# The four chosen experts of a token marked by match_replace in place of a running count over equal logits

### Which function is being tuned?

```python
def moe(h, w_router, b_router, w_gate, b_gate, w_up, b_up, w_down, b_down):
    bsz, L, D = h.shape
    t = h.reshape(bsz * L, D)
    logits = t.astype(jnp.float32) @ w_router.astype(jnp.float32) + b_router.astype(jnp.float32)
    top_v, top_i = lax.top_k(logits, TOP_K)
    top_w = jax.nn.softmax(top_v, axis=-1)
    comb = jnp.sum(jax.nn.one_hot(top_i, N_EXPERTS, dtype=jnp.float32) * top_w[..., None], axis=1)
    comb = comb.astype(h.dtype)
    gate = jnp.einsum('td,edf->tef', t, w_gate) + b_gate
    up = jnp.einsum('td,edf->tef', t, w_up) + b_up
    gate = jnp.minimum(gate, SWIGLU_LIMIT)
    up = jnp.clip(up, -SWIGLU_LIMIT, SWIGLU_LIMIT)
    act = (up + 1.0) * gate * jax.nn.sigmoid(SWIGLU_ALPHA * gate) * comb[..., None]
    out = jnp.einsum('tef,efd->td', act, w_down) + comb @ b_down
    return out.reshape(bsz, L, D)
```

### What was edited?

The strict comparison with the fourth logit, the running count over the logits equal to it (five doubling steps of a copy and an add), and the operations that join the two are replaced. VectorE overwrites the last four of the eight maxima with 3.0e38, lets match_replace write a copy of the logits in which the first occurrence of each of the eight values is -3.0e38, and marks as chosen what is greater than its copy. The wait for the exponentials now stands behind mask_ready; the second buffer of the count is gone.

```diff
-        eq = [at(f"eq{i}", GA + 576 + 256 * i, [P, 2, NE]) for i in range(2)]
+        eq = [at("eq0", GA + 576, [P, 2, NE])]
@@
             for tau in range(2):
                 link(dve.max(m8[:, tau, :], lg[:, tau, :]))
             wide = lambda a: a.broadcast_to([P, 2, NE])
-            fourth = wide(m8[:, :, 3:4])
             tt(eq[0][:, :, :], lg[:, :, :], wide(m8[:, :, 0:1]), ALU.subtract)
             dve.sem_inc(sem("lmax_ready"), 1)
-            tt(gt[:, :, :], lg[:, :, :], fourth, ALU.is_gt)
+            link(dve.memset(m8[:, :, 4:8], 3.0e38))
+            for tau in range(2):
+                link(dve.match_replace(rank[:, tau, :], m8[:, tau, :], lg[:, tau, :], -3.0e38))
+            tt(gt[:, :, :], lg[:, :, :], rank[:, :, :], ALU.is_gt)
+            dve.sem_inc(sem("mask_ready"), 1)
+
             dve.wait_ge(sem("ex_ready"), 1)
-            tt(rank[:, :, :], lg[:, :, :], fourth, ALU.is_equal)
-            link(dve.tensor_copy(eq[0][:, :, :], rank[:, :, :]))
-            a_, b_ = eq
-            for sft in (1, 2, 4, 8, 16):
-                dve.tensor_copy(b_[:, :, 0:sft], a_[:, :, 0:sft])
-                tt(b_[:, :, sft:NE], a_[:, :, sft:NE], a_[:, :, 0:NE - sft], ALU.add)
-                a_, b_ = b_, a_
-            link(dve.tensor_reduce(r1c[:, 0:2], gt[:, :, :], AX.X, ALU.add))
-            tt(a_[:, :, :], a_[:, :, :], wide(r1c[:, 0:2].unsqueeze(2)), ALU.add)
-            link(dve.scalar_tensor_tensor(out=a_[:, :, :], in0=a_[:, :, :], scalar=4.0, in1=rank[:, :, :],
-                                          op0=ALU.is_le, op1=ALU.mult))
-            tt(gt[:, :, :], gt[:, :, :], a_[:, :, :], ALU.add)
-            dve.sem_inc(sem("mask_ready"), 1)
-
             tt(ex[:, :, :], ex[:, :, :], gt[:, :, :], ALU.mult)
```

### What does the profiler show before the change?

The page is one execution under the profiler, slowest core; times in us unless marked ns, Lnnn a source line. Parts: engine busy times, 40 slices in busy tenths (PEclk is TensorE's granted clock), DMA queues, the critical chain, the costliest instruction groups (busy, mean ns, idle before and its releaser), DMA issues.

```text
span 1132.7 us, 32667 instructions
## 1 busy us (share of the span) xinstructions
PE 922.4 (81%) x14118; PEld 550.1 (49%) x14119; DVE 337.3 (30%) x824; ACT 237.2 (21%) x395; POOL 22.0 (2%) x19
## 2 busy tenths in 40 slices
PE   3889599599997868997778879999866999686863
PEld 1557475355553535554444445555533555353531
DVE  7879922422221212221211112222211222111113
ACT  4353722211110101111111111111100111011101
POOL 2000012000000000000000000000000000000000
PEclk9999799699999999999998989999988999899986
DMA  9738998899999999999999999999999999999995
GB/s 381 310 150 345 331 352 367 334 425 426 426 425 426 427 426 426 427 426 428 426 428 426 426 426 426 426 426 426 426 426 426 426 426 427 426 425 425 426 427 167
DMA packets 41938, 451.59 MB, mean 399 GB/s; under 512 B 4426, under 2 KB 4938, under 8 KB 6362
## 3 DMA queue, kind: packets, MB, share of 16 engines
q1 hardware_dynamic: 41162, 450.28, 95.8%
q10 hardware_dynamic: 752, 0.97, 0.3%
HBM read 448.27 MB, written 2.18 MB: 398 GB/s over the span
## 4 chain that ended last, share of the span: by engine, by line
PE 45%; DMA 34%; DVE 11%; SPq 4%; issue 3%; ACT 3%; ACTq 1%; DVEq 0%
DMA ring<-in_w_down 33%; PE ps L940 20%; PE ps L971 12%; SPq L514 4%; PE ps L872 3%; PE ps L819 2%; PE ps L593 2%; ACT SC L548 2%; PE ps L806 1%; DVE acts L1554 1%; DVE upc L1550 1%; DVE actT L1558 1%; DVE upc L1547 1%; DVE prod L1247 1%; DVE ca L1247 1%
## 5 line engine op out<-in xcount | busy, mean ns | idle before, releaser
L940 PE MATMUL ps<-ring,XT 128*32 128x256 f32 x6528 | 400.8, 398 | 76.1 <-DMA ring<-in_w_gate 39.9
L940 PEld LDWEIGHTS ps<-ring,XT 128*32 128x32 f32 x6528 | 215.8, 114 | 226.7 <-DMA ring<-in_w_gate 47.3
L971 PE MATMUL ps<-ring,actT 128*32 128x256 f32 x3264 | 194.7, 389 | 32.7 <-DMA ring<-in_w_down 29.8
L971 PEld LDWEIGHTS ps<-ring,actT 128*32 128x32 f32 x3264 | 101.2, 111 | 112.2 <-DMA ring<-in_w_down 34.7
L1545 DVE TENSOR_SCALAR gcl<-ps 128x256 f32<-128x256 f32 x51 | 21.6, 424 | 272.7 <-PE ps L940 272.7
L1547 DVE TENSOR_SCALAR upc<-ps 128x256 f32<-128x256 f32 x51 | 21.6, 424 | 256.3 <-PE ps L940 256.3
L1220 ACT COPY selT<-ps 128x256 f32<-128x256 f32 x51 | 19.0, 372 | 336.8 <-PE ps L593 336.8
L1217 ACT ACT_TABLE_LOAD x51 | 65.4, 1283 | 3.2 <-DVEq L1508 2.3
L1217 ACT ACTIVATE sgm<-gcl 128x256 f32<-128x256 f32 x51 | 21.3, 417 | 212.0 <-DVE gcl L1545 212.0
L916 PE MATMUL ps<-ys,selT 32*128 32x256 f32 x832 | 63.0, 419 | 0.5 <-ACT ys L1222 0.5
L1222 ACT COPY ys<-ps 128x256 f32<-128x256 f32 x51 | 19.0, 372 | 209.9 <-PE ps L971 209.9
(11 more groups left out here) (254 smaller groups left out, 689.6 us busy)
## 6 DMA issues: line engine op xcount, KB each, us to landing
ring<-in_w_gate SPq DMA_DIRECT2D x64, 2048.0 KB, 30.2
ring<-in_w_up SPq DMA_DIRECT2D x64, 2048.0 KB, 35.8
ring<-in_w_down SPq DMA_DIRECT2D x64, 2048.0 KB, 39.5
ring<-in_w_ada SPq DMA_DIRECT2D x11, 2048.0 KB, 10.1
wout<-in_w_out SPq DMA_DIRECT2D x1, 4096.0 KB, 20.0
w<-in_w_in SPq DMA_DIRECT2D x2, 1536.0 KB, 21.6
wglu<-in_w_glu SPq DMA_DIRECT2D x1, 2304.0 KB, 11.8
spare<-in_w_ada SPq DMA_DIRECT2D x1, 2048.0 KB, 24.8
```

The lines of the kernel that those rows point to most:

```text
L940: ins = pe.matmul(out[32 * fq:32 * fq + 32, :], XT[:, k % 2, (k // 2) * 32:(k // 2) * 32 + 32], w(i)[:, k % 4, fq * QU:(fq + 1) * QU], sta ...
L971: ins = pe.matmul(pY[32 * dq:32 * dq + 32, :], actT[:, k % 2, (k // 2) * 32:(k // 2) * 32 + 32], w(i)[:, k % 4, dq * QU:(dq + 1) * QU], st ...
```

### What were the times without the change?

| | |
|---|---|
| time, median of 3 runs | 1133.61 us (1133.42 to 1134.82) |
| profiled execution, its own time | 1134.5 us |
| its span | 1132.7 us |
| busy: TensorE, VectorE, ScalarE, GpSimd | 922.4, 337.3, 237.2, 22.0 us |
| HBM read | 448.27 MB, 398 GB/s over the span |
| chain that ended last, by engine | PE 45%, DMA 34%, DVE 11%, SPq 4%, issue 3%, ACT 3% |

### What happened to the run time?

Run time stayed within half a per cent, down by 0.15%.

The changed kernel takes 1133.2 us (median of 20 runs, 1131.21 to 1135.12) against 1134.87 us before (20 runs, 1132.09 to 1137.34), a ratio of 0.9985 with an interval of 0.9978 to 0.9992: faster by 1.7 us, or 0.15%. Single runs of either kernel spread over 4 to 5 us, so the two profiled spans, 1132.7 and 1130.1 us, don't give the size of the gain.

A forecast was written before the change was run, and what follows sets the result against it. The prediction took the expert loop as bound by the weight stream at 425 to 428 GB/s; of 2.9 us cut, mending the dip (0.9 + 0.35 us) took 1.2 us off 1133.6, giving 1132.4 us, 1130.6 to 1134.0 in 8 of 10 cases.

The forecast's parts named there:

- no change beyond 0.2%: Whole-kernel time staying within 0.2% of the kernel before, chance 0.81; faster by more 0.14, slower by more 0.05.
- The mechanism: Routing ahead of the expert loop: mask and first issue come 2.9 us earlier, but only about 1.3 us of stream is mended.
- the prediction's unlikely case: Whole 2.9 us gained, 1130.7 us, if the weight stream depends on TensorE all along; faster by over 0.2% had chance 0.14.
- The cut of the chain: VectorE's routing chain before the first mask matmul: mask ready at about 201.3, matmuls at about 201.6 us, 2.9 us earlier.
- The strongest way to the other side: New VectorE chain 1 us longer through dear match_replace and a memset waiting for GpSimd; dip grows, time about 1134.6 us.
- The comparison before was long because of GpSimd: Old strict comparison on VectorE, 1.07 us, ending at 201.23 just after GpSimd's adds at 201.15: length read as a wait.
- The first issue of the loop 2.9 us earlier: SyncE's first weight transfer of the expert loop, at 218.88 us before, would come at about 216.0 us.
- The dip of the stream is what can be mended, 1.3 us: Behind the loop's first issue, 328 and 389 GB/s over two 4 us stretches against 426: 0.9 + 0.35 us of stream.
- The stream never recovers or falls behind later: After the dip the DMA is full; the rest of the 2.9 us only frees slots earlier than the stream needs.

### Why was the prediction right?

The prediction was 1132.4 us, from a gain of 1.2 us, with no change beyond 0.2% as the likeliest case. Measured were 1133.2 us against 1134.87, a gain of 1.7 us (0.9 to 2.5 by the interval), 0.15%. The mechanism holds, and the forecast gain lies within the measured interval. The time itself was helped by luck: the kernel before has a median of 1134.87 over 20 runs where three had given 1133.61, so the base was 1.3 us too low, as much as the whole forecast gain, and the larger gain made up 0.5 us of it.

**The main cause.** The change takes 3.1 us out of the chain that every expert round waits for, and the first weight transfer of the loop over rounds is asked for 3.1 us earlier. The kernel is bound by the weight stream from there on (426 GB/s in nearly every slice of the page), and the 4 MB asked for last ahead of the loop, which need no mask, keep the stream going in the meantime. Only the part of the earlier issue that the stream had been waiting for comes off the end: the stream carried 540 to 600 KB more in the time after those transfers were asked for, 1.3 to 1.4 us at 426 GB/s. Seven kernels, by the lag of the loop's first issue behind the last one ahead of it (from one profiled run each) and by their time against the kernel before (medians of 5 to 20 runs, each against the runs of the kernel before that stood beside it):

| kernel | lag, us | GB/s in the 30 us behind | in 60 us | time against before, us |
|---|---|---|---|---|
| mask ahead of the exponentials | 5.18 | 402 | 413 | -2.1 |
| changed kernel | 6.68 | 402 | 413 | -1.7 |
| changed, six idle copies added | 7.87 | 402 | 413 | -1.6 |
| changed, twelve | 8.73 | 402 | 414 | -0.6 |
| before | 9.75 | 382 | 404 | 0 |
| changed, sixteen | 10.95 | 389 | 404 | +0.95 |
| changed, forty-eight | 17.66 | 293 | 355 | +7.9 |

Below a lag of about 8 us the time is nearly flat: 2.7 us of lag bring 0.5 us. Above it the lag counts nearly in full: from 9.75 to 17.66 us of lag the time rises by 7.9 us (5.2 to 10.1). The change went from 9.75 to 6.68, across the edge, so of its 3.1 us about 1.7 count and the rest is slack. With the mask made a further 1.2 us earlier the kernel took 1132.26 us, 2.1 us below before, where a chain that counts in full would give 4.3 us. That the whole 3.1 us come off the end, the prediction's unlikely case, is excluded by the interval of the change too.

**Step by step.**

- *The cut of the chain, forecast as 2.9 us.* It was 3.08 us. The two match_replace were priced like two maxima, 0.42 us, and took 0.26 us each with their loads, 0.52 us; the memset took 0.07 us. The comparison after them was expected to end when GpSimd does and ended 0.09 us behind it. The strongest way to the other side, a match_replace far dearer than a maximum and a memset held by GpSimd, did not come.
- *The comparison before was long because of GpSimd.* Only argued from one row then, and now seen from both sides. The comparison took 1.07 us and ended 0.08 us after GpSimd's second add; the next one of the same size, with GpSimd done, took 0.22 us. In the kernel that makes the mask ahead of the subtraction for the exponentials, the comparison falls across the end of GpSimd's first add and takes 0.32 us, and the subtraction, now under the second add, takes 1.07 us and ends at 202.75, 0.08 us after it. In the changed kernel the memset (0.07 us) and the match_replace (0.09 and 0.17 us) ran at the same time as GpSimd's second add and were not held. The Trainium skill, in "SBUF — State Buffer", section "Who interferes with whom", states that a VectorE instruction with two SBUF inputs contends with a GpSimd instruction that reads SBUF and that one with at most one such input, outside the modes that use two ports, does not; these rows agree.
- *The first issue of the loop 2.9 us earlier.* Its lag fell by 3.07 us. In the trace it moved by 3.67 us in all, from 218.88 to 215.21, of which 0.60 us is that the last issue ahead of the loop came earlier in that execution.
- *The dip of the stream is what can be mended, 1.3 us.* The dip is gone, and the 30 us behind the last issue ahead of the loop carry 600 KB more, 1.4 us at 426 GB/s. Over 60 us it is 540 KB, 1.3 us. The term, taken as 1.2 us in the forecast, was slightly small at most: the timed gain is 1.7 us, and its interval holds both.
- *The stream never recovers or falls behind later.* With forty-eight idle copies, a lag 9 to 10 us above the edge of about 8, the loss stayed to the end (1142.25 us, 7.9 us above before). The Trainium skill, in "HBM Reference", section "Specifications (TRN2)", states that a core streaming alone measures about 425 GB/s, bounded by its 16 DMA engines; the 426 GB/s of the page agree, and leave no reserve to catch up with.

**What stays open.** The edge is not sharp. The kernel with twelve copies showed no dip in its profiled run at 8.73 us of lag, and yet its median lay 1.0 us above that of the kernel with six; resampling the runs puts this difference between -0.7 and 2.0 us, so it may be none. The kernel with sixteen had 1.2 us more lag than before and carried as much over 60 us. The issue that the lag counts from waits until the residual has been stored behind the weights, 14.0 to 14.8 us after the second store was asked for in the profiled runs, so the lag differs from run to run; that this accounts for the difference was not measured. Nor is all of a lag the chain's: in the profiled runs with sixteen and forty-eight copies and with the mask first, the first round's matmuls took 3.88 us up to the first issue of the loop, at a granted clock of 0.50, and in the other four 3.40 to 3.48 us, at 0.61 to 0.63. Why the DMA engines moved less in the dip while they showed a busy share of 0.98 to 0.99 stays open too. Nor was it settled whether the 0.4 us between the changed kernel and the one with the mask first is real.

### What carries over to other kernels?

Where a serial stretch of arithmetic stands ahead of a loop that the weight stream bounds, count the cut in two parts: how much sooner the loop's first transfer is asked for, and how long the transfers already queued still last at that moment. Here 3.1 us of cut were worth 1.7 us, and the next 1.2 us nothing that could be told from zero. A dip in the GB/s behind the first issue of the loop shows that the stretch still counts; look at the rate and not at the busy share of the DMA engines, which stayed at 0.98 to 0.99 in the dip. Where the rate was even already, a further cut brought next to nothing here. Idle copies put into the changed stretch, six to forty-eight of them, bracketed the edge: nothing was lost at 7.87 us of lag, and the whole gain at 10.95.

### What had not been expected

- Two match_replace of 128x32 with their value loads cost 0.52 us, about as much as two or three of the small linked operations (some 0.2 us each) of which they replaced more than a dozen.
- With forty-eight idle copies in the chain the stream stood at 0 GB/s for at least 4 us while TensorE was working on the first round for most of them, from weights loaded ahead. The stream waits there not for TensorE's start, at 225.41 us, but for the first slot that it gives back, at 229.29 us.
- The kernel before is quieter in three runs (1133.42 to 1134.82) than in thirty (1130.53 to 1138.48): a change of 1.7 us can only be seen with many runs of both.
